# Feed-forward weight loads begun by ScalarE, with weight conversions in the mixing stage and an on-chip beginning

## What was changed

- Later loads of feed-forward weights (the bfloat16 copies) are begun by ScalarE, at the same places in the walk where SyncE began them.
- The weights of the second network are no longer loaded as float32. GpSimd's queue converts them from DRAM to DRAM, one after every sixth piece in the mixing of sequence 0 (22 for `w1` and `w3`, 16 halves of `w2`), and every load of them takes the copy.
- `w_out` is converted from DRAM to DRAM in one step, without the two tiles in SBUF.
- The factors of the first two RMS norms stay on the chip: VectorE multiplies the identity with them, and TensorE multiplies a matrix of ones with that, into PSUM, from which the scaling reads.
- The second 512 tokens of `x` are loaded without waiting for the first, and the second and third weights wait for half of the first 512 tokens.
- The first 16 residual tiles are read from the tiles of `x` that lie in SBUF, not loaded again.
- The scaling of the first two token tiles for the mixing is queued in the middle of the second pass.

The diff, cut to its core:

```diff
@@ -153,7 +154,7 @@
     for kind, s, passes in ((0, 0, 2), (0, 1, 4), (1, 0, 4), (1, 1, 2)):
         for p in range(passes):
             for c in range(NFC):
-                out.append((kind, c, s == 0 and p == 0))
+                out.append((kind, c, kind == 0 and s == 0 and p == 0))
     return out
 
 
...
@@ -184,7 +185,7 @@
             else:
                 n = len(loads)
                 old = there.pop(0) if len(there) == R2 else None
-                loads.append((b, b not in seen, n if old is None else loads[old][2], old))
+                loads.append((b, kind == 0 and b not in seen, n if old is None else loads[old][2], old))
                 seen.add(b)
             there.append(n)
             last[n] = g
...
@@ -356,6 +359,7 @@
             pl.items.popleft()
             if it["what"] == "fin":
                 finish_sum(E, it["job"])
+                E.spread(it["job"])
             elif it["what"] == "sq":
                 squares(E, it["job"], it["k"], it, None)
                 if it["first"] is None:
...
@@ -364,8 +368,6 @@
                     if it["k"] == 7:
                         pl.fins.append([5, it["job"], None])
             else:
-                if it["first"] is not None and it["k"] == 0:
-                    E.rs_load(it)
                 E.scale(it)
                 pl.sc += 1
                 if it["first"] is None:
...
@@ -443,7 +445,6 @@
                 push_squares(E, c, pl.xjob[c])
         if kind == 0 and s == 0 and p == 1:
             E.wqkv_load(0, 0)
-            E.wo_convert(0)
         units = [(c, th) for c in range(NFC) for th in range(T // 512)]
         if kind == 0 and s == 0 and p == 0:
             units[0:6] = [(0, 0), (1, 0), (2, 0), (0, 1), (1, 1), (2, 1)]
...
@@ -459,8 +460,10 @@
                 pl.w2_lim = kind * KIND2 + c - 2
                 w2_ahead(E)
             if kind == 0 and s == 0 and p == 1 and (c, th) == (12, 0):
-                E.wo_convert(1)
+                E.wo_convert()
                 E.tables()
+                for t in range(2):
+                    push_scale(E, "xs", t, pl.sjob[t], 1, "hTm", t)
             u = pl.u
             pl.u += 1
             b1, need = pl.group(u % 2)
...
@@ -521,7 +526,7 @@
                 if g + 2 < g_end:
                     E.xr_load(g + 2)
                 if k == 7 and kind == 0:
-                    pl.fins.append([3, job, ("xs", c, job, 1, "hTm", c) if s == 0 else None])
+                    pl.fins.append([3, job, ("xs", c, job, 1, "hTm", c) if s == 0 and c >= 2 else None])
                     pl.sjob[4 * s + c] = job
                 yield
 
...
@@ -539,6 +544,9 @@
             return
         pl.pieces += 1
         pl.left -= 1
+        if pl.converting and pl.pieces % 6 == 0 and pl.nconv < NFC + 16:
+            E.convert(pl.nconv)
+            pl.nconv += 1
         sums_due(E)
         if pl.pieces % 2 == 0 or len(pl.items) > 2:
             tick(E)
...
@@ -735,10 +743,13 @@
 
     pl.stream = ffn(E, 0, 0, 1024, next_first(0, 0, 2, 1))
     fill_all(E)
-    E.enter([("s_wo", 32)])
+    E.enter([("n_sc", 16), ("n_sq", 16), ("f_ev", pl.ev_first)])
     E.v_ones(0)
     pl.stream, pl.left = ffn(E, 0, 1, 512, next_first(0, 1, 1, None)), 272
+    pl.converting = True
     mixing(E, 0)
+    pl.converting = False
+    assert pl.nconv == NFC + 16
     E.wqkv_load(1, 0)
     pl.stream, pl.left = ffn(E, 1, 0, 512, next_first(1, 0, 1, None)), 272
     fill(E, 7)
...
@@ -786,8 +797,14 @@
         for name, v in free:
             q.wait_ge(name, v)
         for i in range(4):
-            ins = e.matmul(C.ps[:, bank, i:i + 1], lhsT=C.acc[self.pl.acc_of[job]][:, i:509 + i:4], rhs=C.ones[:, :], start=True, stop=True)
+            ins = e.matmul(C.ps[:, bank, i:i + 1], lhsT=C.acc[self.pl.acc_of[job]][:, slice(i * 128, i * 128 + 128) if job < 2 else slice(i, 509 + i, 4)], rhs=C.ones[:, :], start=True, stop=True)
         ins.then_inc(C.sem["f_mm"], 1)
+
+    def spread(self, job):
+        C, q, e = self.C, self.q, self.e
+        q.wait_ge("c_p", 3)
+        q.wait_ge("n_dg", job + 1)
+        e.matmul(C.ps[:, 4 + job, :], lhsT=C.rsb[1][:, 0:128], rhs=C.rsb[0][:, :], start=True, stop=True).then_inc(C.sem["n_bc"], 1)
 
     def qkv(self, s, a, dt):
         C, q, e = self.C, self.q, self.e
...
@@ -1002,14 +1019,6 @@
             q.wait_ge("n_ad", pl.ad - 1)
         e.activation(out=dst[:, :], in_=src[:, :], func=AF.Square, scale=1.0 / 32.0).then_inc(C.sem["n_sq"], 1)
 
-    def sums(self, job, j, bank, free):
-        if job < 2:
-            self.C.rs_store(self, job)
-
-    def rs_load(self, it):
-        if it["n"] < 2:
-            self.C.rs_fetch(self, it)
-
     def qkv(self, s, a, dt):
         C, q, e = self.C, self.q, self.e
         P = s * 4 + a
...
@@ -1108,6 +1117,36 @@
         e.activation(out=C.oT[:, :].rearrange("p (a b) -> p a b", b=128), in_=C.psb[3][:, 0:4, :], func=AF.Identity,
                      scale=C.gout[:, 0:1]).then_inc(C.sem["h_oe"], 1)
 
+    def w13_load(self, n):
+        kind, c, first = SEQ13[n]
+        if first:
+            return
+        C, q, e = self.C, self.q, self.e
+        if kind == 0:
+            n0 = self.pl.st13[(kind, c)]
+            q.wait_ge("s_w13_%d" % (n0 % R13), C.keep13[n0])
+        else:
+            q.wait_ge("c_b", 16 * (NFC + 16))
+        q.wait_ge("f_mm", self.pl.free13[n - R13])
+        if SEQ13[n - R13][2]:
+            q.wait_ge("s_w13_%d" % (n % R13), C.keep13[n - R13])
+        e.dma_start(out=C.w13[n % R13][:, :, :, :], in_=C.w13_b[kind][c]).then_inc(C.sem["d_w13_%d" % (n % R13)], 16)
+
+    def w2_load(self, m):
+        (kind, d, half), first, slot, old = LOAD2[m]
+        if first:
+            return
+        C, q, e = self.C, self.q, self.e
+        if kind == 0:
+            m0 = self.pl.st2[kind, d, half]
+            q.wait_ge("s_w2_%d" % LOAD2[m0][2], C.keep2[m0])
+        else:
+            q.wait_ge("c_b", 16 * (NFC + 16))
+        q.wait_ge(*self.pl.free2[old])
+        if LOAD2[old][1]:
+            q.wait_ge("s_w2_%d" % slot, C.keep2[old])
+        e.dma_start(out=C.w2s[slot][:, :, :], in_=C.w2_b[kind][d, half]).then_inc(C.sem["d_w2_%d" % slot], 16)
+
 
 
 
...
@@ -1139,15 +1178,23 @@
     def w2_out(self, g, j, bank):
         C, q, e = self.C, self.q, self.e
         q.wait_ge("f_mm", j + 1)
-        q.wait_ge("d_xr_%d" % (g % RX), 16 * (g // RX + 1))
         xr = C.xr[g % RX][:, :]
-        e.scalar_tensor_tensor(out=xr, in0=C.ps[:, bank, :], scalar=0.25, in1=xr, op0=ALU.mult, op1=ALU.add).then_inc(C.sem["f_ev"], 1)
+        if g < 16:
+            q.wait_ge("s_xr_%d" % (g % RX), 16 * (g // RX))
+            q.wait_ge("n_sq", self.pl.xr_sq.get(g - RX, 0))
+            x = C.x0[8 * GROUP2[g][2] + GROUP2[g][3]][:, :]
+        else:
+            q.wait_ge(*C.loadxr[g])
+            x = xr
+        e.scalar_tensor_tensor(out=xr, in0=C.ps[:, bank, :], scalar=0.25, in1=x, op0=ALU.mult, op1=ALU.add).then_inc(C.sem["f_ev"], 1)
 
     def sums(self, job, j, bank, free):
         C, q, e = self.C, self.q, self.e
         q.wait_ge("f_mm", j + 1)
         n = self.pl.fin_at[job]
-        q.wait_ge("s_rs_%d" % (n % 2), 16 * (n // 2))
+        if n >= 2:
+            q.wait_ge("n_dg", 2)
+            q.wait_ge("s_rs_%d" % (n % 2), 16 * (n // 2 - 1))
         e.tensor_scalar(out=C.rv[n % 2][:, :], in0=C.ps[:, bank, 0:4], scalar1=EPS, scalar2=None, op0=ALU.add).then_inc(C.sem["f_ev"], 1)
 
     def square(self, job, k, src, ready, quick, free):
...
@@ -1170,12 +1225,17 @@
         for name, v in it["waits"]:
             q.wait_ge(name, v)
         q.wait_ge("d_cf", 16)
-        q.wait_ge("d_rs_%d" % (it["n"] % 2), 16 * (it["n"] // 2 + 1))
+        if it["first"] is None:
+            q.wait_ge("d_rs_%d" % (it["n"] % 2), 16 * (it["n"] // 2))
+            rs = C.rsb[it["n"] % 2][:, :]
+        else:
+            q.wait_ge("n_bc", it["job"] + 1)
+            rs = C.ps[:, 4 + it["job"], :]
         q.wait_ge(*C.x_there(it))
         k = it["k"]
         dst = C.hT[at][:, k, :] if kind == "hT" else C.hTm[:, at % 4, k, :]
         col = GAM + 8 * it["gain"] + k
-        e.scalar_tensor_tensor(out=dst, in0=C.x_tile(it)[:, :], scalar=C.cf[:, col:col + 1], in1=C.rsb[it["n"] % 2][:, :], op0=ALU.mult,
+        e.scalar_tensor_tensor(out=dst, in0=C.x_tile(it)[:, :], scalar=C.cf[:, col:col + 1], in1=rs, op0=ALU.mult,
                                op1=ALU.mult).then_inc(C.sem["n_sc"], 1)
 
     def v_ones(self, s):
...
@@ -1330,13 +1390,14 @@
 
 
 class Gpsimd(Walk):
-    last = ("c_p", 2)
+    last = ("c_p", 3)
 
     def setup(self):
         C, q, e = self.C, self.q, self.e
         e.memset(C.mh[:, :], -0.5).then_inc(C.sem["c_p"], 1)
         e.memset(C.ones[:, :], 1.0).then_inc(C.sem["c_p"], 1)
-        q.wait_ge("c_p", 2)
+        e.memset(C.rsb[1][:, 0:128], 1.0).then_inc(C.sem["c_p"], 1)
+        q.wait_ge("c_p", 3)
 
     def w13_load(self, n):
         kind, c, first = SEQ13[n]
...
@@ -1345,7 +1406,6 @@
```

(112 more changed lines are left out.)

## The computation

```python
for layer in range(DEPTH):
    x = x + 0.5 * _swiglu(_rms_norm(x, ffn1_norm[layer]), ffn1_w1[layer], ffn1_w3[layer], ffn1_w2[layer])
    h = _rms_norm(x, mix_norm[layer])
    proj = h @ w_in[layer]
    aq, ak, av, hq, hf, hi, hg = jnp.split(proj, split_at, axis=-1)
    ...
    attn_out = _dilated_attention(aq, ak, av).astype(x.dtype).reshape(b, s, ATTN_WIDTH)
    rec = _hgrn2(...)
    rec = _rms_norm(rec, hg_out_norm[layer]) * jax.nn.silu(hg.reshape(b, s, HG_HEADS, HG_VDIM))
    mixed = jnp.concatenate([attn_out, rec.reshape(b, s, HG_WIDTH)], axis=-1)
    x = x + mixed @ w_out[layer]
    x = x + 0.5 * _swiglu(_rms_norm(x, ffn2_norm[layer]), ffn2_w1[layer], ffn2_w3[layer], ffn2_w2[layer])

def _swiglu(h, w1, w3, w2):
    return (jax.nn.silu(h @ w1) * (h @ w3)) @ w2
```

## Where the time went without the edit

| | us |
|---|---|
| median of 3 runs | 3076.51 |
| lowest to highest | 3054.54 to 3153.04 |
| the profiled execution | 3061.31 |
| its span, core 6, the slowest | 3059.8 |
| TensorE busy with matmuls (PE) | 2746.1 (90%) |
| VectorE busy (DVE) | 1404.1 (46%) |
| ScalarE busy (ACT) | 764.9 (25%) |
| GpSimd busy (POOL) | 539.8 (18%) |

### Its profile

The page is one execution under the profiler, slowest core; times in us unless marked ns, Lnnn a source line. Parts: engine busy times, 40 slices in busy tenths (PEclk is TensorE's granted clock), DMA queues, the critical chain, the costliest instruction groups (busy, mean ns, idle before and its releaser), DMA issues.

```text
span 3059.8 us, 46485 instructions; the slowest of 8 cores (3022.0 to 3059.8 us)
## 1 busy us (share of the span) xinstructions
PE 2746.1 (90%) x14974; PEld 1350.7 (44%) x15256; DVE 1404.1 (46%) x2695; ACT 764.9 (25%) x1586; POOL 539.8 (18%) x546
## 2 busy tenths in 40 slices
PE   2797889989999999999967878999999998999999
PEld 1343444445455444444433434454444444444444
DVE  2243244255455443887244434554258844332331
ACT  1210111134344333333111313333223322110110
POOL 0311200231341420211232121311101114000000
PEclk9899999999999999999988989999999999999999
DMA  5789844654646550534999776455334377227225
GB/s 113 157 170 226 233 123 130 216 151 145 168 112 180 150 145 22 151 99 126 265 241 196 174 177 177 128 159 144 80 91 129 105 242 258 73 97 226 78 66 179
DMA packets 229022, 466.73 MB, mean 153 GB/s; under 512 B 58736, under 2 KB 73200, under 8 KB 226352
## 3 DMA queue, kind: packets, MB, share of 16 engines
q1 hardware_dynamic: 211152, 411.81, 44.1%
q0 software_dynamic: 17056, 51.39, 11.1%
q10 hardware_dynamic: 576, 0.53, 0.2%
HBM read 412.99 MB, written 102.02 MB: 168 GB/s over the span
## 4 chain that ended last, share of the span: by engine, by line
PE 62%; DMA 19%; DVE 7%; issue 5%; POOL 3%; SPq 2%; ACT 1%; DVEq 0%; POOLq 0%; ACTq 0%
PE ps L762 16%; PE ps L769 16%; PE ps L779 14%; PE ps L806 4%; PE ps L872 4%; DMA w13b<-w13s 3%; DMA xt<-xs 2%; PE ps L831 2%; DMA rden<-stage 2%; DMA xt<-x 2%; DMA stage<-rden 1%; DMA w13s<-w 1%; PE ps L850 1%; POOL stage L1401 1%; DVE stage L1309 1%
## 5 line engine op out<-in xcount | busy, mean ns | idle before, releaser
L762 PE MATMUL ps<-hT,w13s 128*128 128x512 bf16 x2041 | 509.5, 391 | 94.1 <-DMA w13s<-w 45.6
L769 PE MATMUL ps<-hT,w13s 128*128 128x512 bf16 x2037 | 504.9, 389 | 23.0 <-DVE ft L1134 16.6
L779 PE MATMUL ps<-gT,w2s 128*128 128x512 bf16 x2047 | 482.4, 386 | 21.9 <-DMA w2s<-w 17.0
L1134 DVE SCALAR_TENSOR_TENSOR ft<-ft,ps 128x512 f32<-128x512 f32 x352 | 241.2, 685 | 500.0 <-PE ps L769 463.5
L983 ACT ACTIVATE ft<-ps 128x512 f32<-128x512 f32 x352 | 209.8, 596 | 906.2 <-PE ps L762 891.1
L762 PEld LDWEIGHTS ps<-hT,w13s 128*128 128x128 bf16 x2112 | 203.2, 100 | 344.1 <-issue 133.2
L779 PEld LDWEIGHTS ps<-gT,w2s 128*128 128x128 bf16 x2112 | 205.4, 99 | 267.0 <-issue 44.0
L769 PEld LDWEIGHTS ps<-hT,w13s 128*128 128x128 bf16 x2112 | 203.2, 100 | 268.1 <-issue 54.6
L1373 POOL TENSOR_TENSOR acc<-acc,sqb 128x512 f32<-128x512 f32 x154 | 200.1, 1299 | 552.7 <-ACT sqb L1003 544.8
L1224 DVE TENSOR_TENSOR stage<-stage,cb_sb 128x512 bf16<-128x512 bf16 (+1 forms) x304 | 137.1, 456 | 183.8 <-ACT stage L1053 175.6
L806 PE MATMUL ps<-stage,hTm 128*128 128x384 bf16 x1024 | 189.7, 342 | 28.5 <-DVE stage L1232 16.7
(11 more groups left out here) (117 smaller groups left out, 2655.8 us busy)
## 6 DMA issues: line engine op xcount, KB each, us to landing
w13s<-w13b SPq DMA_DIRECT2D x220, 512.0 KB, 4.1
w2s<-w2b SPq DMA_DIRECT2D x112, 352.0 KB, 4.8
xt<-xs SPq DMA_DIRECT2D x128, 256.0 KB, 6.4
xt<-x SPq DMA_DIRECT2D x96, 256.0 KB, 7.2
w13s<-w POOLq DMA_DIRECT2D x44, 512.0 KB, 8.3
w13b<-w13s SPq DMA_DIRECT2D x44, 512.0 KB, 8.1
xr<-x SPq DMA_DIRECT2D x64, 256.0 KB, 4.7
xs<-xr SPq DMA_DIRECT2D x64, 256.0 KB, 4.1
```

The costliest lines, as they stand in the source:

```text
L762: ins = e.matmul(C.ps[:, bank, :], lhsT=C.w13[n % R13][:, 0, kc, :], rhs=C.hT[th][:, kc, :], start=(kc == 0), stop=(kc == 7))
L769: ins = e.matmul(C.ps[:, bank, :], lhsT=C.w13[n % R13][:, 1, kc, :], rhs=C.hT[th][:, kc, :], start=(kc == 0), stop=(kc == 7))
L779: ins = e.matmul(C.ps[:, bank, :], lhsT=C.w2s[LOAD2[n][2]][:, c % 11, :], rhs=C.gT[th][:, c, :], start=(c == 0), stop=(c == NFC - 1))
L1134: e.scalar_tensor_tensor(out=C.ft[u % 2][:, :], in0=C.ft[u % 2][:, :], scalar=1.0, in1=C.ps[:, bank, :], op0=ALU.add, op1=ALU.mult).then_i ...
```

## Measured

The edit saved 1.3% of the run time.

The changed kernel takes 3042.91 us as the median of 4 runs, the kernel before 3078.17 us as the median of 4 (one run more than was known ahead). In some executions the cores of one die show a lower granted clock and take longer; every ratio here is of the executions without that, and where the profiled one had it (the last experiment) the lengths are those of the other die's cores. The ratio to the kernel before is 0.987, with a 95% interval of 0.9825 to 0.9914: about 40 us faster, where 75 had been forecast. The measured time lies above the forecast range of 2940 to 3035 us. The profiled execution took 3035.71 us.

The account below looks back on a forecast made before the run. TensorE was taken to bound the kernel, busy for 90% of the span. From 3061 us: minus 12 (beginning), minus 60 (second network's start), plus 5 (conversions), minus 8 (queue, scaling) gives 2986 us, range 2940 to 3035.

Parts of the forecast that it names:

- the start of the second network: Start of the second feed-forward network: converting its float32 weights earlier, in the mixing stage, takes off 60 us.
- where DMA has room: Mixing stage: the weight conversions moved there cost only a little, 5 us, because DMA has room.
- The beginning: Kernel start: norm factors no longer go through DRAM; about 19 us go, 7 may come back, net 12 us.
- The exchange of the norm factors: Kernel start: a VectorE multiply and small matmul, 3.5 us per pair, replace 26 us of DRAM trips; about 19 us saved.
- a first pass said to be fed by loads: First feed-forward pass: it is fed by loads and may give back 7 of the 19 us saved.
- shorter queues and the earlier scaling: SyncE's queue, without the removed residual loads and the weight loads, and earlier scaling for the mixing: may give 8 us.
- 45 us of waits and 15 us of clock: Second network's start: 37 us of TensorE's weight waits, about 8 us of waits hanging on those transfers, about 15 us of clock.
- ScalarE as issuer: ScalarE beginning the weight loads: small price, about 0.38 us an issue, with tanh hardly later.
- the forecast's strongest counter-case: ScalarE's chain ahead of tanh: some 370 issues with their waits add 140 us, about 3126 us; slower by over 2%: 0.04.

Follow-up runs that it names:

- the last experiment: Changed kernel with 22 conversions moved to the first network's second pass and 16 to the first mixing's recurrence, paced by TensorE; 3014.95 us, one counted run, no ratio.

## Afterwards

### Why the prediction was wrong

**The main cause.** The conversion of the second network's weights was not taken away by the change, it was moved, and it costs almost as much at the new place. At the old place, the start of the second network, its removal gave 61 us in the attention of the second mixing (568.8 to 507.5 us). At the new place, the attention of the first mixing, the kernel lost 70 us (537.2 to 607.5 us). With the conversions left out and all else kept, the first attention took 554.2 us and the kernel 0.9636 of the time before (interval 0.9558 to 0.9713), against 0.987 with them: the conversions bring 53 of the 70 us.

**The step that failed** is the sentence that in the mixing stage, "where DMA has room", the conversions would cost 5 us: they cost 53 us in the first attention. The forecast gave no row for that room. The share of busy transfer engines in the first attention was 0.54 before and 0.68 with the conversions on core 0, and both look like room. But TensorE waits in the attention for single transfers and for work that hangs on them: the denominators go to DRAM and back, the values are reloaded, the next weight chunk must be there. Averaged over the cores, TensorE's waits for transfers were 42.2 us with the conversions and 8.2 us without, and its waits for other engines 50.2 and 41.4 us. On core 0 it waited 20.2 us for weights (1.4 without conversions), 12.4 us for the store of the attention's last output (5.1), 9.4 us for the values (none) and 29.6 us (14.9 + 14.7) for PSUM to be emptied behind the denominators (15.6). The transfers landed later, by medians averaged over the cores: the reload of the values in 12.2 us instead of 8.6, a weight load in 5.8 instead of 4.8, the store of the reciprocals in 5.2 instead of 3.6. The granted clock of that stretch on core 0 was 0.97 before, 0.93 with the conversions and 0.95 without them. The Trainium skill ("DMA: Bandwidth & Descriptors", section "Queues, rings and completion order") says that each transfer engine takes the queues that have work for it in turn, a packet at a time. The trace agrees in so far as transfers of other queues land later while the conversions run, by the numbers above.

**The beginning was forecast right in its mechanism and too small in its size.** The exchange of the norm factors was to save 19 us: the two stretches from GpSimd's power to the first scaling shrank from 19.2 and 8.2 us to 3.8 and 3.2 us, that is 20.3 us. The prediction took off 7 of them again, for a first pass said to be fed by loads, and added 8 for shorter queues and the earlier scaling: 20 us in all. The way to the first mixing shrank by 45.7 us: 15.4 up to the first tanh, 14 in the first pass, 16 in the second. In the second pass TensorE had waited 13.2 us on core 0 for VectorE to empty PSUM and now waits for nothing. Some 5 of these 16 us go with the new issuer: with SyncE beginning the weight loads and all else as changed, the second pass took 242.9 us instead of 237.3, and TensorE waited 5.3 us there for VectorE to empty PSUM instead of 0.3 (means of the cores). Which of the small edits gave the rest was not separated. It was luck for the total: with the 20 us that were forecast the kernel would have gained some 17 us (an estimate, 42.4 - 25.7) and not 42.

**The start of the second network** was forecast at 60 us and gave 61.3 in the second attention, and some of the 8.8 us ahead of it. This term was right in its sum. Its parts cannot be read that closely: in the second attention TensorE's idle and busy time fell by 50 and 8 us on core 0 and by 35 and 26 us on core 4, where 45 us of waits and 15 us of clock had been forecast.

**ScalarE as issuer** was forecast to cost little, and no cost was found: with SyncE beginning the loads and all else as changed, the ratio was 0.9863 (interval 0.9714 to 1.0012) and the first attention took 610.7 us, against 612.4 with ScalarE (means of the eight cores). An issue on ScalarE takes 0.326 us (median of 242), and the engine is busy for a quarter of the span; the 140 us of the forecast's strongest counter-case did not come. The Trainium skill ("DMA: Bandwidth & Descriptors", "Issuing engines are not separate DMA queues") states that another issuing engine saves only the time to begin a transfer. The first attention agrees, with 610.7 against 612.4 us; why the second pass was 5 us longer with SyncE was not separated.

**Rivals for the way in which conversions cost.** One is that they start in bursts, three within 1.5 us. When each was held back until TensorE had come to its place, TensorE's waits for transfers fell from 42.2 to 26.3 us (mean of the cores), but the first attention still needed 600.0 us: GpSimd now stood ahead of the conversions, and TensorE's waits for PSUM behind the denominators rose from 24.6 to 35.0 us. So bursts make up part of the waits, and what conversions spread without such a wait would cost was not run. Another rival, that only the attention is sensitive, fell: with 22 conversions put into the second feed-forward pass, that pass took 290.5 instead of 237.3 us, because loads of `x` came late (16.6 instead of 6.1 us on core 4), VectorE stood at them in its order, and PSUM was not emptied. In the recurrence 16 smaller conversions cost less than 2 us (265.7 us, against 264.0 with none). There too other transfers run beside them, but TensorE's longest wait on core 4 was 5.1 us, and it was for ScalarE.

**What stays open.** Without conversions the first attention is still 17 us longer than before (554.2 against 537.2 us); no run separated that. ScalarE as issuer is not excluded for these 17 us, since SyncE was not tried without conversions. Whether all 38 conversions would fit into the recurrence was not tried.

### What to carry to other kernels

Work that is moved to where an engine looks idle still costs what the work beside it waits for: price a background transfer by the landings that it delays and by who stands behind them, not by the share of busy transfer engines. Ask of the new place whether short round trips, or an engine that takes its steps in order behind a load, lie on the way there; a conversion cost 1.9 us in the attention (53 us for 28), 2.4 us in a dense pass and, a smaller one, about 0.1 us in the recurrence. A row of one core can mislead: the reload of the values went from 9.4 to 24.3 us on core 0 and from 8.6 to 12.2 on the mean of the cores. When a change has several parts, cut both traces at common events and make a ledger; a small net gain can be two large terms that cancel.

### What the runs showed that was not expected

The dense second pass, where TensorE waits for nothing in the changed kernel (core 0), was at least as sensitive to background transfers as the attention (53 us for 22 conversions). A ScalarE that begins 370 transfers between its own steps cost nothing that could be measured, and the second pass was 5 us shorter with it. And of the waits that the conversions added for TensorE in the first attention, most are for a transfer that TensorE itself needs: 34 us, against 9 us that came by way of GpSimd, ScalarE and VectorE (means of the cores).
